# A hybrid encoder block in fp32: key mix on GpSimd, a reordered GpSimd body, and one head sum of 512 columns

### What is the reference?

```python
w_log = -softplus(-(w0 + tanh(wd) @ w_lora_up)) - 0.5
decay = exp(-exp(w_log))
a = sigmoid(a0 + ad @ a_lora_up)
kk = heads(k * k_k); kk = kk / max(sqrt(sum(kk * kk)), 1e-12)
k = k * (1.0 + (a - 1.0) * k_a)                       # key mix, then the new key
S = S * w_t - (S kk_t)(kk_t * a_t)^T + v_t k_t^T      # removal and addition, per token
y = S r_t
bonus = sum(r * k * r_k, axis=-1) * v                 # per head
```

### Which lines change?

The key mix (four operations of 128x128) goes from ScalarE to GpSimd, and with the new key it goes to the head of GpSimd's part for group k+2. GpSimd then waits for `bt` before it starts `gate_norm` and `key_query`. The weight r_k is no longer part of the stationary matrix of the bonus sum: GpSimd multiplies it into `rk` with one more 128x512 operation, and TensorE sums over a head with one matmul of 512 columns instead of four of 128. ScalarE loses `mixing`. On TensorE the transposes of `bt` of group k+1 stand behind `key_scales` and `scale_back`. What goes with it is the preparation of group 0, the counts of two semaphores and the two constants.

```diff
 # GpSimd
+            def mixing(n):
+                pool.wait_ge(S["th_done"], n + 1)
+                for m in range(HP):
+                    pool.tensor_scalar(at("k_mix", n)[:, m, :], at("th", n)[:, 1, m * L:(m + 1) * L], hc[:, 0, m:m + 1], hc[:, 1, m:m + 1],
+                                       ALU.mult, ALU.add).then_inc(S["kmix_done"], 1)
...
             def key_query(n, par):
...
                 pool.tensor_tensor(rk[par][:], zin[par][:, 0:4, :], at("k_new", n)[:], ALU.mult).then_inc(S["rk_done"], 1)
+                pool.wait_ge(S["rk_done"], 2 * n + 1)
+                pool.tensor_tensor(rk[par][:], rk[par][:], hc[:, 3, :].unsqueeze(2).to_broadcast([P, HP, L]), ALU.mult).then_inc(S["rk_done"], 1)
...
                 if ahead:
                     n = k + 2
+                    mixing(n)
+                    key_mixed(n, par)
                     rates(n)
                     scaled_query(n, par)
+                    scaled_key(n)
+                    pool.wait_ge(S["bt_done"], n + 1)
                     gate_norm(n)
-                    key_mixed(n, par)
-                    scaled_key(n)
                     key_query(n, par)
...
             split_job(FIRST_AHEAD + 1, 0)
+            pool.wait_ge(S["fold_st1"], FOLDED)
+            mixing(0)
             key_mixed(0, 0)
 # ScalarE
-            def mixing(n):
-                act.wait_ge(S["th_done"], n + 1)
-                if n:
-                    act.wait_ge(S["knew_done"], n)
-                for m in range(HP):
-                    act.activation(at("k_mix", n)[:, m, :], at("th", n)[:, 1, m * L:(m + 1) * L], ACT.Identity, bias=hc[:, 1, m:m + 1],
-                                   scale=hc[:, 0, m:m + 1]).then_inc(S["kmix_done"], 1)
...
                     token_major(b, v_tok[1 - par], "vtr", "vtc", 6)
-                if ahead:
-                    mixing(n)
-                if scores:
                     token_major(b, b_tok[1 - par], "btr", "btc", 3)
 # TensorE
-                pe.wait_ge(S["rk_done"], n + 1)
+                pe.wait_ge(S["rk_done"], 2 * n + 2)
                 pe.wait_ge(S["ktc"], n + 1)
-                for m in range(HP):
-                    mm = pe.matmul(cols(2, m), rkx[:, m, :], rk[par][:, m, :], start=True, stop=True)
-                mm.then_inc(S["bon_ps"], 1)
+                pe.matmul(ps[:, 2, :], heads[:], rk[par][:].rearrange("p m t -> p (m t)"), start=True, stop=True).then_inc(S["bon_ps"], 1)
...
                     merge(b, q, 3)
-                    turn(b, bt, "bt_done", (S["sg_vh"], min(b + 2, GROUPS)), 3, "btr")
                 if ahead:
                     key_scales(n)
                 if state:
                     scale_back(k, behind)
                 if behind:
+                    turn(b, bt, "bt_done", (S["sg_vh"], min(b + 2, GROUPS)), 3, "btr")
                     cross(b, q, 4)
                     merge(b, q, 4)
```

More of the change, by code:

```diff
@@ L71, in hybrid_block_kernel @@
 def hybrid_block_kernel(nc, xT, memT, gains, weights, shift_mu, w_lora, a_lora, g_lora, head_cols,
-                        kk_rows, lnx_rows, kk_cols, rk_spread, w_spatialT, b_spatial, sgu_ln, consts, cen,
+                        kk_rows, lnx_rows, kk_cols, head_ones, w_spatialT, b_spatial, sgu_ln, consts, cen,
                         head_mean, scan_reset, block_masks, tri_masks, half_ident, tri_wide, outT):
@@ L200, in hybrid_block_kernel @@
         gl = rw("gl", [P, RH * RN])
-        hc = rw("hc", [P, 3, HP])
+        hc = rw("hc", [P, 4, HP])
         kkr = rw("kkr", [P, 2, P])
         lnr = rw("lnr", [P, 2, P])
-        rkx = rw("rkx", [P, HP, P])
+        heads = rw("heads", [P, P])
         kkc = rw("kkc", [P, HP, 32])
@@ L302, in hybrid_block_kernel @@
                                          ("t_lo", "gs_done", GROUPS), ("values_half", "kn_ps", GROUPS), ("met_rows", "bon_ps", GROUPS),
-                                         ("t_dif", "knew_done", GROUPS), ("tile_free", "rr_done", GROUPS), ("part_free", "kt_done", GROUPS), ("fin_pool", "rk_done", GROUPS), ("scaled_x", "wend_done", GROUPS), ("raw_st", "zs1", 8 * GROUPS),
+                                         ("t_dif", "knew_done", GROUPS), ("tile_free", "rr_done", GROUPS), ("part_free", "kt_done", GROUPS), ("fin_pool", "rk_done", 2 * GROUPS), ("scaled_x", "wend_done", GROUPS), ("raw_st", "zs1", 8 * GROUPS),
                                          ("scr_in0", "fold_st0", FOLDED), ("scr_in1", "fold_st1", FOLDED),
@@ L535, in load_consts @@
                 for dst, src in ((wl, w_lora), (al, a_lora), (gl, g_lora), (hc, head_cols), (kkr, kk_rows), (lnr, lnx_rows),
-                                 (rkx, rk_spread), (kkc, kk_cols), (hm, head_mean), (cent, cen), (id_in, half_ident), (tri_w, tri_wide),
+                                 (heads, head_ones), (kkc, kk_cols), (hm, head_mean), (cent, cen), (id_in, half_ident), (tri_w, tri_wide),
                                  (reset, scan_reset), (low_in, block_masks), (tri_in, tri_masks), (wsr, w_spatialT)):
@@ L560, in load_keys @@
                     sp.wait_ge(S["kk_done"], n - 1)
-                    sp.wait_ge(S["rk_done"], n - 1)
+                    sp.wait_ge(S["rk_done"], 2 * (n - 1))
                     sp.wait_ge(S["rr_done"], n - 1)
@@ L911, in key_mixed @@
                     pool.wait_ge(S["kt_done"], n)
-                    pool.wait_ge(S["rk_done"], n)
+                    pool.wait_ge(S["rk_done"], 2 * n)
                 pool.tensor_tensor(at("k_new", n)[:], zin[par][:, 4:8, :], at("k_mix", n)[:], ALU.mult).then_inc(S["knew_done"], 1)
@@ L1322, in _ @@
                         act.wait_ge(S["fold_st0"], FOLDED)
-                        act.wait_ge(S["fold_st1"], FOLDED)
                         roots(0)
-                        mixing(0)
                         exps(0, 0)
@@ L3196 @@
     arrays["g_lora"] = A(np.asarray(g_lora_up[0]))
-    arrays["head_cols"] = A(np.stack([col(k_a[0]), np.zeros((P, HP), np.float32), col(lnx_b[0])], 1))
+    arrays["head_cols"] = A(np.stack([col(k_a[0]), np.zeros((P, HP), np.float32), col(lnx_b[0]), col(np.asarray(r_k[0]).reshape(-1))], 1))
     def on_rows(g):
@@ L3210 @@
     arrays["kk_cols"] = kk_cols.reshape(P, HP, 32)
-    spread = np.zeros((2, RN, HP, 2, RN), np.float32)
-    for e in range(2):
-        spread[e, :, :, e, :] = np.asarray(r_k[0]).reshape(HP, 2, RN)[:, e].T[:, :, None]
-    arrays["rk_spread"] = spread.reshape(P, HP, P)
+    arrays["head_ones"] = np.kron(np.eye(2), np.ones((RN, RN))).astype(np.float32)
     arrays["w_spatialT"] = A(np.asarray(w_spatial[0]).transpose(2, 0, 1))
```

### Where does the old version spend its time?

The page is one execution under the profiler, slowest core; times in us unless marked ns, Lnnn a source line. Parts: engine busy times, 40 slices in busy tenths (PEclk is TensorE's granted clock), DMA queues, the critical chain, the costliest instruction groups (busy, mean ns, idle before and its releaser), DMA issues. The chain is left out here.

```text
span 2998.0 us, 56487 instructions
## 1 busy us (share of the span) xinstructions
PE 2907.9 (97%) x23786; PEld 2488.6 (83%) x23786; DVE 1628.9 (54%) x2059; ACT 1025.6 (34%) x1804; POOL 1436.2 (48%) x993
## 2 busy tenths in 40 slices
PE   8999999989999999999999999999999999999998
PEld 7888888888888878987888888887998788888887
DVE  7331643267777752327766664545233976664452
ACT  4112311345554532324333332232232533332222
POOL 4554544344545446246555542556427655443244
PEclk9999999989999999999999999999999999999999
DMA  4533455512122231111333336454111233336632
GB/s 160 173 105 102 147 165 159 153 46 63 48 67 66 64 112 42 43 50 64 113 119 141 129 145 229 165 197 154 43 50 49 81 114 128 135 119 236 227 141 84
DMA packets 175989, 346.86 MB, mean 116 GB/s; under 512 B 47232, under 2 KB 104576, under 8 KB 170112
## 3 DMA queue, kind: packets, MB, share of 16 engines
q1 hardware_dynamic: 175744, 343.35, 33.7%
HBM read 240.53 MB, written 102.76 MB: 115 GB/s over the span
## 5 line engine op out<-in xcount | busy, mean ns | idle before, releaser
L806 POOL TENSOR_TENSOR w_lo<-w_raw,w_hi 128x512 fp32r<-128x512 f32 x256 | 381.7, 1514 | 504.3 <-ACT w_hi L1097 500.5
L1663 PE MATMUL ps<-a_hi,w_hi 128*128 128x512 f32 x1140 | 446.4, 392 | 15.9 <-DVE a_lo L2381 9.9
L1663 PE MATMUL ps<-a_lo,w_hi 128*128 128x512 f32 x1140 | 444.7, 390 | 0.0
L1097 ACT ACTIVATE w_hi<-w_raw 128x512 fp32r<-128x512 f32 x252 | 144.8, 623 | 655.4 <-PE ps L1663 519.7
L1663 PE MATMUL ps<-a_hi,w_lo 128*128 128x512 f32 x1140 | 351.4, 390 | 0.0
L2201 PE MATMUL ps<-a_hi,w_hi 128*128 128x512 f32 x800 | 313.3, 392 | 11.3 <-ACT u_t L1484 4.9
L2201 PE MATMUL ps<-a_hi,w_lo 128*128 128x512 f32 x800 | 312.0, 390 | 0.0
L2201 PE MATMUL ps<-a_lo,w_hi 128*128 128x512 f32 x800 | 311.9, 390 | 0.0
L1663 PEld LDWEIGHTS ps<-a_hi,w_hi 128*128 128x128 f32 x1140 | 214.5, 188 | 62.2 <-DVE a_lo L2381 9.9
L1663 PEld LDWEIGHTS ps<-a_hi,w_lo 128*128 128x128 f32 x1140 | 214.5, 188 | 45.0
L1663 PEld LDWEIGHTS ps<-a_lo,w_hi 128*128 128x128 f32 x1140 | 214.6, 188 | 44.1 <-issue 0.2
(11 more groups left out here) (364 smaller groups left out, 6392.5 us busy)
## 6 DMA issues: line engine op xcount, KB each, us to landing
w_raw<-in_weights SPq DMA_DIRECT2D x228, 512.0 KB, 4.0
hidden<-hid SPq DMA_DIRECT2D x44, 1024.0 KB, 3.8
zT<-z_out SPq DMA_DIRECT2D x44, 512.0 KB, 3.9
a_hi<-hidden SPq DMA_DIRECT2D x44, 512.0 KB, 8.4
a_lo<-hidden SPq DMA_DIRECT2D x44, 512.0 KB, 9.6
w_raw<-kvw SPq DMA_DIRECT2D x32, 512.0 KB, 3.3
suv<-zT SPq DMA_DIRECT2D x16, 512.0 KB, 4.8
x<-in_xT SPq DMA_DIRECT2D x16, 512.0 KB, 5.7
```

Of the source, the lines that this page charges most:

```text
L806: pool.tensor_tensor(low_t[:, u, part, :], w_raw[:, u, part, :], high[:, u, part, :].bitcast(F32), ALU.subtract).then_inc(S["w_lo_done"], 1)
L1097: act.activation(split_into(pair)[0][:, u, part, :], w_raw[:, u, part, :], ACT.Copy).then_inc(S["w_hi_done"], 1)
L1663: mm = pe.matmul(to[:, nb, 0:w], wt[:, u, k, :], r[:, k, nb * w:(nb + 1) * w], start=(k == 0 and r is hi_in and wt is w_hi), stop=(k == kn ...
```

### How long did it take before?

| quantity | value |
|---|---|
| median of 3 executions | 2998.53 us (2993.15 to 3002.44) |
| profiled execution, device time | 2999.77 us |
| its span in the trace | 2998.0 us |
| TensorE busy | 2907.9 us, 97% |
| VectorE busy | 1628.9 us, 54% |
| GpSimd busy | 1436.2 us, 48% |
| ScalarE busy | 1025.6 us, 34% |

### What happened to the run time?

The edit saved 0.66% of the run time.

The changed kernel takes 2979.11 us (median of 4 runs, 2976.29 to 2982.38) against 2998.59 us for the kernel before beside it. The ratio is 0.9934, with a 95% interval of 0.9916 to 0.9951: 19.5 us faster.

A forecast was written before the change was run, and what follows sets the result against it. TensorE, nearly full in the scan, was taken to wait 1.30 us a pass for VectorE. At most 1.6 us saved less 0.7 us of new waiting gave net 0.9 us over 15 passes, 13 us: 2985 us, range 2970 to 3001.

The forecast's parts named there:

- stands still for 1.30 us a pass behind VectorE: At TensorE's first score product in each scan pass: a 1.30 us wait for VectorE, which should vanish.
- the estimate that `qr` and `bt` fall to about 0.7 us each: On VectorE ahead of the first score product: with GpSimd quiet, both at about 0.7, some 1.8 us less in all.
- The count: Over the scan: a net saving of 0.9 us in each of 15 passes, 13 us.
- the price of the key mix beside `sig` and `cum`: On VectorE: slowed `sig` and `cum` delay the inverse level by up to 1 us; 0.7 us of TensorE waiting expected.
- the fastest `qr` of the kernel before: On VectorE: 0.69 us at best against 1.49 as a rule, read as the time without GpSimd multiplying beside it.
- The head sum: Bonus sum of 1.16 us on TensorE: same columns, fewer instructions and weight loads, an estimated 0.3 us less.
- The key scales' earlier place: On TensorE: key scales come earlier, counted as further help against the 1.30 us wait, without a size.
- GpSimd's added time: Key mix and new key: an estimated 3 us of GpSimd, fitting into 10.14 us of idling before `aw`.
- The feared way to a slower kernel: `sig` and `cum` more than double, late level carries through: 0.7 us beyond the 1.6 saved, 15 passes, near 3009 us.

### Why was the prediction right in direction and short in size?

The main cause of the 19.5 us: two VectorE multiplies, `qr` and `bt`, no longer wait for GpSimd operations beside them. They took 1.49 and 1.75 us, now 0.69 and 0.68, and a wait of TensorE of 1.30 us behind them, in 13 of the 14 passes of the scan, is gone. With GpSimd made to wait for `bt` in the kernel before (its gate norm then stands behind the scaled key), and the key mix, the head sum and TensorE's order untouched, the time was already 2983.11 us, 0.9946 of the kernel before, against 0.9934 for the whole change; the 14 passes lost 19.82 us by it, of 21.42.

The quiet is enough for this, but not the only way to it. The new TensorE order alone also ended the wait (0.07 us left), because the normalised keys, and with them `qr` and `bt`, come earlier on VectorE; and the changed kernel without GpSimd's wait for `bt` took 2986.55 us with no wait there, though `bt` was back at 1.76 us. The two parts remove the same wait, so their gains do not add up.

Point by point:

- That TensorE is nearly full in the scan and stands still for 1.30 us a pass behind VectorE was right, and so was the estimate that `qr` and `bt` fall to about 0.7 us each. In the changed kernel VectorE has 1.09 us in hand at that place. The count was too high: the saving was forecast for 15 passes, and the wait stood in 13.
- The step that failed was the price of the key mix beside `sig` and `cum`, two VectorE operations, put at 0.7 us a pass on the assumption that VectorE is the one slowed. It was nothing. `sig` started 0.07 us ahead of the key mix, and GpSimd was held: the first two key-mix operations took 0.94 and 1.34 us, the other two 0.46 and 0.44. `sig` kept its 0.69 us; `cum` went from 1.22 to 1.35, and these 0.13 us came out of a wait for ScalarE behind it, which fell from 0.29 to 0.15 us. TensorE's product behind that started 1.09 us after the matmuls ahead of it, as before, and so did not wait.
- The assumption rested on a misreading: the fastest `qr` of the kernel before, 0.69 us, was taken for one without a GpSimd multiply beside it. There was one; `qr` had started 0.04 us ahead of it, and it was the GpSimd multiply that took 1.68 us. What counts is which engine starts first.
- The head sum was put at 0.3 us less, with fewer instructions. It takes 1.05 us instead of 1.09. With four sums left as they were, passes as short as 27.56 us were measured, against 27.55 with one.
- So 13 us were forecast and 19.5 measured because 0.7 us of cost did not come and 0.26 us of the saving on the head sum did not either: 0.44 us net in each of 15 passes, 6.6 us. That this closes the gap so well is partly luck, since 15 passes were two too many. About 2.5 us of TensorE's idle time over the 14 passes went at other places, which were not traced.
- The key scales' earlier place was counted as help without a number. Alone it gave 2994.33 us (ratio 0.9976). It put GpSimd's work on the multiply of the state by its decay, which went from 0.43 to 0.83 and then 1.37 us, and that took part of the gain.
- What was missed is this third operation. Undoing a part of the change hit it: with the old TensorE order it took 1.13 us and TensorE waited 0.44 for it, and without the wait for `bt` it took 0.72 to 1.27. Holding GpSimd back until the state was multiplied brought a mean pass from 28.26 to 27.78 us in the one and from 28.31 to 27.98 in the other (without one pass in which the granted clock fell to the lower level, 1.2 GHz, for 6.8 us). In the changed kernel it takes 0.54 in most passes.
- GpSimd's added time was under-estimated without harm: the key mix and the new key took 4.4 us (3.14 and 1.27) and not 3. Four key-mix operations at the undisturbed 0.45 us and the new key would be 3.1 us, as estimated; the rest is the time for which `sig` and `cum` held GpSimd. The new key ended just before the exponential that `aw` waits for (856.16 and 856.19).
- The feared way to a slower kernel, `sig` and `cum` more than doubling, did not occur.

### What carries over to other kernels?

A VectorE operation that is twice as long as its like elsewhere in the same trace, with a GpSimd operation ending about one undisturbed duration before its end (`qr` ended 0.55 us after `k_new` and takes 0.69 alone), is a hidden wait; look for it in the minimum against the median of a line. Do not spread work over GpSimd without asking which VectorE operation TensorE waits for next: a semaphore that keeps GpSimd quiet for that one costs little where GpSimd has idle time (before the change it was busy for 198.33 of 411.10 us in the scan; with that semaphore alone TensorE waited for `kt`, which then comes later, about 0.13 us in 11 of 14 passes). Check after any reorder that the collision has not moved to another operation on the path; here an order that costs nothing by itself lost about 6 us in that way, 0.43 us in a mean pass.

### What did the hardware show that was not expected?

- The blocking goes both ways and by who starts first: beside GpSimd, `bt` took 1.75 for 0.68 us, `qr` 1.49 for 0.69, `h_st` about 1.37 for 0.43; where VectorE was first, GpSimd's `v_lnb` took 1.60 for 1.27 and `rk` 1.71 for 1.27. Operations with one operand in PSUM, `kk` (0.69) and `y_n` (0.68), kept these times in the kernel before with GpSimd's `v_lnb` and `k_new` at work beside them.
- A held operation ended behind its holder by its own undisturbed duration less 0.13 to 0.19 us: `qr` 0.55 us after `k_new` (0.69 alone), `bt` 0.54 after `kt` (0.68), `h_st` 0.28 after `bonus` (0.43), `v_lnb` 1.13 after `qr` (1.27), the first key-mix operation 0.32 after `sig` (0.45), the second 0.26 after `cum`. `sig` has one tensor operand and held GpSimd all the same.
- The scan `cum` is no exception, though it only went from 1.22 to 1.35 us beside the key mix: it ended 1.07 us after the first key-mix operation (853.68 and 852.61), 0.15 less than its 1.22 alone, and that operation had only 0.28 us to go when `cum` began.
- The key mix on GpSimd looks costly, 3.14 us for four 128x128 operations, but is not: the two that had `sig` and `cum` beside them took 0.94 and 1.34 us, the two others 0.46 and 0.44. On ScalarE the same operation took 0.48 us in the kernel before. It had room here, since GpSimd idled for 5.53 us ahead of it.
- One fp32 matmul of 512 columns is hardly faster than four of 128 (1.05 against 1.09 us), though the trace shows two matmul instructions and two weight loads for it, and eight of each for the four.
